# Order of the weights' splits at three stage boundaries of a two-block transformer kernel

**Trace summary.** How to read it: one execution, slowest core, us unless ns; L and a number is a source line. 1 busy time by engine, 2 the same in 40 slices (tenths; PEclk the granted TensorE clock), 3 DMA queues, 4 the chain that set the end, 5 groups by cost and what they waited for, 6 DMA issues and landing times.

```text
span 1680.5 us, 23641 instructions
## 1 busy us (share of the span) xinstructions
PE 1603.0 (95%) x8762; PEld 1361.5 (81%) x8762; DVE 1023.4 (61%) x1774; ACT 831.5 (49%) x1598; POOL 94.9 (6%) x159
## 2 busy tenths in 40 slices
PE   7997999999999999999999999899999998999988
PEld 6986787787778888887878989787878787888877
DVE  5567876786545656555224433798575556548873
ACT  6645666665433555554123212687453463336763
POOL 1321400001000000000000000000000000000000
PEclk9999999999999999999999999999999998999999
DMA  7531121112442233332322323111122211231011
GB/s 212 151 86 46 38 68 52 58 57 104 140 139 76 76 100 100 100 87 84 101 85 76 101 87 95 51 51 53 50 77 75 76 51 59 75 101 64 26 51 51
DMA packets 148960, 135.61 MB, mean 81 GB/s; under 512 B 9072, under 2 KB 142960, under 8 KB 148864
## 3 DMA queue, kind: packets, MB, share of 16 engines
q1 hardware_dynamic: 143744, 120.04, 23.4%
q0 software_dynamic: 4544, 13.67, 2.5%
q10 hardware_dynamic: 576, 0.60, 0.1%
HBM read 124.07 MB, written 7.34 MB: 78 GB/s over the span
## 4 chain that ended last, share of the span: by engine, by line
PE 78%; DVE 11%; ACT 6%; issue 4%; DMA 1%; POOL 0%; DVEq 0%; ACTq 0%
PE bank L291 21%; PE bank L292 21%; PE bank L293 21%; PE bank L1245 2%; PE bank L1208 2%; PE bank L1231 2%; DVE wlo L284 1%; PE bank L1248 1%; ACT whi L277 1%; DVE ptl L1400 1%; PE bank L2763 1%; PE bank L2064 1%; ACT pr L3180 1%; DVE nm L1383 1%; PE bank L2091 1%
## 5 line engine op out<-in xcount | busy, mean ns | idle before, releaser
L291 PE MATMUL bank<-hh,whi 128*128 128x512 f32 (+3 forms) x1208 | 466.3, 386 | 14.4 <-DVE wlo L284 6.3
L292 PE MATMUL bank<-hl,whi 128*128 128x512 f32 (+3 forms) x1208 | 455.7, 377 | 0.0
L293 PE MATMUL bank<-hh,wlo 128*128 128x512 f32 (+3 forms) x1208 | 455.6, 377 | 0.0
L277 ACT ACTIVATE whi<-wraw 128x2048 fp32r<-128x2048 f32 x111 | 212.3, 1913 | 299.5 <-PE bank L293 299.5
L284 DVE TENSOR_TENSOR wlo<-wraw,whi 128x2048 fp32r<-128x2048 f32 x111 | 254.1, 2289 | 158.9 <-ACT whi L277 158.0
L291 PEld LDWEIGHTS bank<-hh,whi 128*128 128x128 f32 (+2 forms) x1208 | 230.5, 191 | 57.4 <-issue 7.1
L293 PEld LDWEIGHTS bank<-hh,wlo 128*128 128x128 f32 (+2 forms) x1208 | 230.4, 191 | 44.0
L292 PEld LDWEIGHTS bank<-hl,whi 128*128 128x128 f32 (+2 forms) x1208 | 230.8, 191 | 38.4 <-issue 0.2
L291 PE MATMUL bank<-ah,whi 128*128 128x512 f32 (+1 forms) x240 | 88.4, 368 | 2.9 <-DVE al L3303 1.5
L1289 ACT ACTIVATE pr<-bank,nm 128x128 f32<-128x128 f32 (+3 forms) x128 | 66.5, 531 | 48.1 <-DVE nm L1383 48.0
L1400 DVE TENSOR_TENSOR ptl<-bank,pth 128x128 fp32r<-128x128 f32 (+3 forms) x128 | 56.6, 485 | 52.9 <-ACT pth L1307 52.6
(11 more groups left out here) (415 smaller groups left out, 3060.2 us busy)
## 6 DMA issues: line engine op xcount, KB each, us to landing
wraw<-in_w_in_a_dram SPq DMA_DIRECT2D x52, 512.0 KB, 4.5
wraw<-in_w_up_dram SPq DMA_DIRECT2D x42, 512.0 KB, 4.8
wraw<-in_w_in_dram SPq DMA_DIRECT2D x34, 512.0 KB, 4.7
wraw<-in_w_in_c_dram SPq DMA_DIRECT2D x18, 512.0 KB, 4.8
wraw<-in_w_down_dram SPq DMA_DIRECT2D x16, 512.0 KB, 4.1
wraw<-in_w_out_a_dram SPq DMA_DIRECT2D x16, 512.0 KB, 4.0
aside<-stage POOLq DMA_DIRECT2D x20, 256.0 KB, 2.3
wraw<-in_w_attn_br_dram SPq DMA_DIRECT2D x8, 512.0 KB, 4.0
```

The costliest lines, as they stand in the source:

```text
L277: act.activation(whi[:, p], wraw[:, p], ACT.Copy).then_inc(w_hi_done, 1)
L291: pe.matmul(out, ws[0], hs[0], start=first, stop=False)
L292: pe.matmul(out, ws[0], hs[1], start=False, stop=False)
L293: return pe.matmul(out, ws[1], hs[0], start=False, stop=last)
```

**Old kernel.**

| | before |
|---|---|
| median of 3 runs | 1678.47 us |
| the profiled execution | 1682.46 us, span 1680.5 us |
| PE busy | 1603.0 us (95%) |
| PEld busy | 1361.5 us (81%) |
| DVE busy | 1023.4 us (61%) |
| ACT busy | 831.5 us (49%) |
| chain that ended last, by engine | PE 78%, DVE 11%, ACT 6%, issue 4%, DMA 1% |
| one split of weights, ACT L277 (x111) | 1913 ns |
| one split of weights, DVE L284 (x111) | 2289 ns |
| granted TensorE clock, whole span | 0.981 |

**Reference program.**

```python
def token_mixer(h, ...):
    z = h @ w_in
    ...
    q = rope(rms_norm(q, q_norm_w), pos) * SCALE
    k = rope(rms_norm(kv[:, :, :, 0], k_norm_w[:, None, :]), pos)
    y_pool = pool_mixer(u_pool, pool_w, pool_scale) @ w_pool_br
    y_attn = nsa_attention(q, k, v, nsa_g, cmp_pos, cmp_w1, cmp_b1, cmp_w2) @ w_attn_br
    merged = merge_g[:, :, 0] * y_pool + merge_g[:, :, 1] * y_attn
    return merged @ w_o

def even_layer(h, w_in, ...):
    proj = h @ w_in
    q, k, v, g_a, z, xbc, dt_raw = jnp.split(proj, EVEN_SPLITS, axis=-1)
    ...
    attn = diff_attention(q, k, v, lam, alibi_slopes(DA_HEADS))
    attn = rmsnorm(attn, subln_w) * (1.0 - lambda_init)
    y_a = attn.reshape(b, s, DA_WIDTH) * jax.nn.silu(g_a)
    ...
    return jnp.concatenate([y_a, y_b], axis=-1) @ w_out

# diff_attention, for each head: two softmaxes over causal, ALiBi-biased logits
    p = jax.nn.softmax(logits, axis=-1)
    attn = p[:, :, 0] - lam * p[:, :, 1]
    return jnp.einsum('bqhs,bshe->bqhe', attn.astype(v.dtype), v)
```

**Patch.** In the front, the last item's two splits (the ones of n = 7) are taken out and stand in the attention: ScalarE's behind the exps of unit 0, VectorE's behind `scaled(0)`, which itself moved ahead of `maxima(1)`. `queries_high(0)` and `queries_low(0)` come first in the attention. In the attention's loop `queries_low` for the next pair of heads moves ahead of `scaled(u)`, and each `split_lo` becomes two halves of four slices each, in two units. In the merge's last step VectorE's second split comes behind the two `ml` operations. At the differential attention's beginning the diagonal of head 0 is made ahead of the splits, one item's splits move from there into step 2 (ScalarE) and step 3 (VectorE) of head 0, and `diff_low(1, 0)` moves from step 0 to step 1.

```diff
+    def split_lo_part(dve, b, part):
+
+        p, ks = b % 2, slice(4 * part, 4 * part + 4)
+        dve.wait_ge(w_hi_done, b + 1)
+        ins = dve.tensor_tensor(wlo[:, p, ks], wraw[:, p, ks], whi[:, p, ks].bitcast(F32), ALU.subtract)
+        if part:
+            ins.then_inc(w_lo_done, 1)
...
@@ the front, scalar
-                if n % 2:
+                if n % 2 and n < 7:
                     split_hi(act, n0 + 6 + n // 2)
@@ first attention, scalar
+            queries_high(0)
             wide(act, 9)
             root(act, 10)
-            queries_high(0)
             wide(act, 10)
             act.wait_ge(r_done, 11)
             for i in range(TT):
                 expo(0, i)
+            split_hi(act, n0 + 1)
@@ first attention, vector
+            queries_low(0)
             cmp_in(dve, 2, bank[7])
             scale_r(dve, 9)
             rope_out(dve, 10)
-            queries_low(0)
             maxima(0)
             scale_r(dve, 10)
             cmp_in(dve, 3, bank[5])
+            scaled(0)
+            split_lo(dve, n0 + 1)
             for u in range(UNITS + 2):
...
-                if u < UNITS:
+                if u % 4 == 2 and u // 4 + 1 < NH // 2:
+                    queries_low(u // 4 + 1)
+                if 0 < u < UNITS:
                     scaled(u)
...
-                if u % 4 == 2 and u // 4 + 1 < NH // 2:
-                    queries_low(u // 4 + 1)
+                for t in range(done_tiles(u - 4), done_tiles(u - 3)):
+                    if t % 2:
+                        split_lo_part(dve, n0 + 2 + t // 2, 1)
                 for t in range(done_tiles(u - 3), done_tiles(u - 2)):
                     if t % 2:
-                        split_lo(dve, n0 + 2 + t // 2)
+                        split_lo_part(dve, n0 + 2 + t // 2, 0)
+                        if u == UNITS + 1:
+                            split_lo_part(dve, n0 + 2 + t // 2, 1)
@@ merge, vector
-                split_lo(dve, b + 2)
+                if i < MI - 1:
+                    split_lo(dve, b + 2)
                 for t in range(2):
                     dve.wait_ge(g_high, 2 * i + t + 1)
                     dve.tensor_tensor(ml[:, 2 * i + t, :], mt[:, t, :], mh[:, 2 * i + t, :].bitcast(F32),
                                       ALU.subtract).then_inc(g_low, 1)
+                if i == MI - 1:
+                    split_lo(dve, b + 2)
@@ differential attention's values, scalar
-            with act.Fori(0, 2) as i:
-                for j in range(2):
-                    split_hi(act, n0 + 2 + j, i)
+            act.activation(dg2[:, 0, :], ident[:, :], ACT.Copy, scale=slopes(DA_H)[0]).then_inc(dg_done, 1)
+            for b in range(n0 + 2, n0 + 5):
+                split_hi(act, b)
@@ differential attention's values, vector (the loop is written out)
-                    split_lo(dve, n0 + 2 + j, i)
+                if c < 3:
+                    split_lo(dve, n0 + 2 + c)
@@ differential attention, scalar
-            diag(0)
             act.wait_ge(l_step, 2)
...
-                    if i == 2 and h % 2 == 0 and h:
+                    if i == 2 and h % 2 == 0:
                         split_hi(act, n0 + h // 2 + 1)
@@ differential attention, vector
-                    if h + 1 < DA_H and i < 2:
+                    if u == 1:
+                        diff_low(dve, 1, 0)
+                    if u and h + 1 < DA_H and i < 2:
                         diff_low(dve, h + 1, i)
-                    if i == 3 and h % 2 == 0 and h:
+                    if i == 3 and h % 2 == 0:
                         split_lo(dve, n0 + h // 2 + 1)
```

More of the change, by code:

```diff
@@ L2033, in _ @@
             diff_low(dve, 0, 1)
[L2034 to L2040, removed]
-                    split_lo(dve, n0 + 2 + j, i)
+            for c in range(4):
+                for half in range(2):
+                    dve.wait_ge(tiles, 2 * n0 + 2 * c + half + 1)
+                    dve.tensor_copy(v2[:, 2 * half:2 * half + 2, IC * c:IC * c + IC],
+                                    bank[2 * (c % 2) + half][:, :].rearrange("p (t n) -> p t n", t=2)) \
+                        .then_inc(drained, 1)
+                if c < 3:
+                    split_lo(dve, n0 + 2 + c)
         return m0
```

**Forecast.** The prediction took TensorE to bound the kernel where the change acts, with only its few waits and the clock behind them to win. Terms summed to -12.5 us, less 1 for new small waits: 1667 us, between 1660 and 1674.

**Outcome.** About level: a run takes 0.31% less time than it did.

The changed kernel takes 1670.22 us (median of 11 runs, 1666.45 to 1675.43), the kernel before 1678.14 us (median of 11 runs beside it, 1670.51 to 1681.78). The ratio is 0.9969 with a 95% interval of 0.9957 to 0.9981: faster by about 5.2 us (3.2 to 7.2), where 11.5 were forecast. The two medians are 7.9 us apart and the two means 5.9; the text goes by the ratio.

What follows compares the result with a forecast made beforehand.

Steps and rivals of the forecast that it cites:

- beginning of the first attention: First attention's start: TensorE's 5.7 us wait for the queries' low parts goes, 2.2 us given back at second unit's maxima: -3.5.
- a later wait for queries: First attention, a later head pair's queries: the other 2.3 us of wait goes for the most part: -2 us.
- merge's end, clock with it: Merge's end: ml comes 2.28 us earlier, the 2.3 us wait disappears, 1 us of clock is taken: -3.3.
- clock in the attention: First attention: the same loss of clock behind its two waits is won back, an estimate: -1.2 us.
- differential attention: Differential attention: waits for dg (2.1) and first weighed scores (2.5) go, the moved split takes about 2 back: -2.5 us.
- +1: No single place given: 1 us lost to new small waits of TensorE.
- a term of 0: Five waits for ptl: as likely shorter by halved splits as longer by delayed operations: 0 us.
- The rival that was feared: First attention: queries_low delays scaled() in seven units, 1.39 us each, clock loss doubling it: 19.5 us, 1685.5; slower 0.04.

**Why the prediction was right about the direction and wrong about the size.**

**What was forecast.** 1667 us from 1678.5, the sum of -3.5 (beginning of the first attention), -2 (a later wait for queries), -3.3 (merge's end, clock with it), -1.2 (clock in the attention), -2.5 (differential attention) and +1. The median after, 1670.2 us, lies in the range of 1660 to 1674, but the ratio of 0.9969 (0.9957 to 0.9981) makes it 5.2 us faster, less than half of the 11.5 forecast. Between the traces before and after, the places that the sum names earn 8.7 us: 1.6 at the first attention's beginning, -1.2 in units 6 and 7, 2.0 in the rest of the attention, 3.6 at the merge's end and 2.7 in the differential attention. Another 1.9 us are lost behind them, which leaves 6.8.

**The main cause of the gain.** TensorE no longer waits for operations that stood behind a split of 2.29 us on VectorE or 1.9 us on ScalarE. At the places that the change touches its waits sum to 26.5 us before and 17.7 after: the attention's beginning 8.4 and 5.1, its later units 8.5 and 8.7, the merge's end 3.1 and 0, the differential attention 6.5 and 3.9. With the attention's part alone the kernel took 0.998 of the time before, with the merge's and the differential attention's alone 0.9977; both intervals exclude 1.

**The merge's end: right.** There TensorE waited 2.3 us for `ml`, behind a split, and its clock fell; both were forecast to go. The 36 matmuls with `w_o` went from 12.28 to 8.71 us, 3.6 us against a term of 3.3. In every kernel with this part TensorE kept its 2.4 GHz there (8.17 to 8.73 us in the five other traces), and with the old order it fell to 1.2 GHz for 3.4 us again (11.97 us).

**The differential attention: right.** Waits of 2.1 and 2.5 us were to go and 2 us to come back. Its first scores wait 0.8 us instead of 2.1, and the six steps behind them take 24.56 us instead of 25.90: 2.7 us together, against 2.5. What came back are 0.8 us at the first scores, 0.7 at the second step's and 0.8 more ahead of a projection's matmul.

**The attention's beginning: right about the wait, in its size helped by luck, and short by the clock.** The 5.7 us wait for the first queries went (0.3 are left), and 2.2 us were to come back because the split now stands ahead of the second unit's maxima; the waits fell by 3.3 us against a term of 3.5. That the two agree is luck in part: the new wait is 3.3 us and not 2.2, another of 0.4 us is longer, and a wait of 2.4 us for the first unit's scaled rows, which the sum didn't hold, fell by 1.6. Moving the split one place later took the new wait for the exps from 3.3 to 1.1 us, the 2.2 us that were counted. (Ahead of the queries stood nine small operations behind the split, where the prediction read four; the sum doesn't use them.) But the clock drops at the new wait as it did at the old. The two stretches with 6.8 us at 1.2 GHz, before and then after (stretch, length, busy PE, PEld, DVE, ACT, POOL, granted clock, DMA share, GB/s):

```profile
135.00:148.00 13.00, 7.28 (x35) 6.57 (x34) 8.66 (x17) 5.46 (x13) 0.00 (x0) 0.74 0.29 85
```

```profile
144.00:157.00 13.00, 9.71 (x39) 8.35 (x40) 10.32 (x22) 7.35 (x23) 0.00 (x0) 0.74 0.27 81
```

Both have a mean clock of 0.74, but before, 2.5 us of the slow time lay in the wait, where they cost nothing, and after only 0.3; TensorE is busy for 9.71 of the 13 us. With the split behind the maxima the first scores to unit 3's took 20.52 us instead of 24.22, 3.7 us for a wait that is 2.2 us shorter. In this pair of traces the time from one matmul, 12 us ahead of the first scores before the change, to unit 3's scores fell from 32.03 to 30.39 us, 1.6 us where 3.5 were forecast. How much the clock takes back on the average isn't shown: another trace with the old beginning took 34.41 us, with 17 us at 1.2 GHz, and four others with the new one 29.8 to 31.8.

**The queries of unit 6: the step that failed.** The prediction took 2 us for the removal of a 2.3 us wait, and read it as a matter of order: the queries' subtraction stood behind the softmax's sums. The order was half of it. That subtraction took 3.00 us where it takes 1.39 at the other pairs, because GpSimd's additions for the window of 16 ran beside it, which the trace before shows (the next pair's subtraction last):

```profile
202.53 4.16 POOL L1170 TENSOR_TENSOR pa<-pa 128x512 f32<-128x512 f32 x3
...
202.55 3.00 DVE L1374 TENSOR_TENSOR qs<-qt,qs 64x512 fp32r<-64x512 f32 x2
205.59 1.09 DVE L1400 TENSOR_TENSOR ptl<-bank,pth 128x128 fp32r<-128x128 f32 x3
...
238.15 1.39 DVE L1374 TENSOR_TENSOR qs<-qt,qs 64x512 fp32r<-64x512 f32 x2
```

With the queries first, the same additions fall on the four scalings (3.93 us instead of 1.28) and on the `rs` and `crs` products (0.97 and 1.24 instead of 0.17 and 0.18), and TensorE waits 2.6 us for the scalings. The split's second half, which comes a unit later and now behind these stretched operations, adds a wait of 1.9 us; it goes when the halves go, and also when GpSimd's work goes. The same matmuls through units 6 and 7 took 20.11 us before and 21.33 after, 1.2 us more where 2 us less were forecast. With GpSimd's fourth window left out, and the order as changed, they took 15.20 us, and the scalings 1.31; with the loop in its old order 20.09. The clock behind these waits stayed low as well, for 3.4 us in both kernels, and its share of the forecast's 1.2 us with it.

The Trainium skill, page "SBUF — State Buffer", section "Who interferes with whom", says that VectorE and GpSimd share a pair of ports to SBUF, and that a VectorE instruction with two SBUF inputs contends there with a GpSimd instruction that reads SBUF. It counts `tensor_scalar` among the instructions that can enter a two-port mode, in which whoever issues first has the pair for the whole instruction and the other is blocked. The traces agree: the operations that were stretched are of those kinds, and `ptl` (one input from PSUM) took its usual 1.09 us for three beside GpSimd's additions of the kernel before.

**The halved splits and the rest of the loop: a term of 0 that gave something back.** With whole splits TensorE's waits for `ptl` are 5.4 us, with halves 3.2, and another of 0.8 us goes; about 1 us of small waits for scaled rows is new, from the queries' new place. From unit 9 to the merge's last 5 us the kernel took 268.69 us before and 266.68 after (268.59 with whole splits, 268.69 with the loop in its old order). In these 2 us are 1.6 us of clock: a stretch of 3.4 us at 1.2 GHz at the attention's end is in the three traces with the queries at their old place and in none of the five with the new.

**The rival that was feared** (seven delays of `scaled` by the queries, 1.39 us each, with the clock behind each) came true in one unit of seven, and there because of GpSimd; the others cost about 1 us of waits together.

**What stays open.** The profiled executions differ by 12.4 us and the kernels by 5.2. The profile before has slow stretches of 3.4 us at places that the change doesn't touch and where the profile after has none; before first, then after:

```profile
540.00:550.00 10.00, 8.28 (x49) 7.31 (x48) 6.31 (x14) 3.62 (x6) 0.00 (x0) 0.83 0.42 110
565.00:575.00 10.00, 7.98 (x37) 6.68 (x36) 8.00 (x9) 6.06 (x8) 0.00 (x0) 0.83 0.40 105
```

```profile
530.00:540.00 10.00, 8.10 (x58) 6.93 (x58) 7.43 (x17) 4.38 (x8) 0.00 (x0) 1.00 0.40 107
554.00:564.00 10.00, 7.98 (x48) 6.94 (x47) 7.55 (x10) 6.35 (x8) 0.00 (x0) 1.00 0.38 103
```

They explain 2.7 of the 4.1 us between the merge and the differential attention, since with the attention's part alone, which changes nothing there, that stretch took 558.66 us (561.37 before). They don't belong to the change either way: the changed kernel with whole splits has both of them and took 560.0 us there, two others with one of them 558.9, the changed kernel with none of them 557.3. One more at 115 us is worth 1.6 us, the idle time in the merge 1.0, and the first 16 us of the span differ by 0.4. Taken off, about 6.8 us of the 12.4 are left, inside the measured 3.2 to 7.2.

Open is why it isn't the 8.7 us that the changed places earn, or the 8.8 us of waits that went. The difference is a loss of 1.9 us from the sixth step of the differential attention to the end, with the same code in all. Four of the five traces with both halves of the change took about 588.0 us for it, and the fifth and the three others 585.9 to 586.1. 1.6 us of it arise about 100 us into that part, where the four have a second slow stretch of 3.4 us. One trace of each kernel can't tell whether that belongs to the change or to chance.

**What to carry to other kernels.**

Before taking a wait as the price of an order, compare the operation that ends it with its own kind elsewhere in the trace: one that takes twice as long as usual may be held by a neighbour, and moving it can hand the hold to whatever stands there next, as it did here. A split or another long operation that nobody needs at once was best put behind the last short one that an engine downstream waits for, not merely behind the first: one place later made its stretch 3.7 us shorter. Compare two kernels by the starts of the same matmuls and by the granted clock of each stretch; the difference of two profiled spans isn't the difference of the kernels.

**What the runs showed of the hardware.**

The clock fell behind short waits, and not behind all of them. In unit 6 a wait of 2.3 to 2.6 us came with a slow stretch of 3.4 us (at 1.2 GHz instead of 2.4) in all seven traces that have such a wait, and with none in the one trace without the wait; but the 2.5 us wait in the differential attention before the change had none, and the 1.1 us wait for the exps, with the split behind the maxima, had none where the 3.3 us wait had 6.8 us of it. The executions of one kernel ranged over 8 to 11.5 us, and the mean granted clock of all of them from 0.978 to 0.988: among the changed kernel's eleven the slowest (1675.43 us) had 0.981 and the fastest (1666.45 us) 0.985. GpSimd's work for one window, its additions 1.03 and 3.63 us, cost 6.1 us of TensorE's time in units 6 and 7 (21.33 against 15.20 us), though GpSimd is busy for 6% of the span.
